# A decoder layer with 32 experts: output projection by rows, router inside it, other order and size of expert weight transfers

**Trace summary.** One profiled execution on the slowest core, in us unless ns is written; L12 is line 12 of the kernel. 1 busy time (PEld: TensorE's weight loads), 2 busy tenths in 40 slices (PEclk: granted clock), 3 DMA queues, 4 the chain that ended last, 5 costly groups with the idle time before them and its releaser, 6 DMA issues.

```text
span 1384.3 us, 20630 instructions
## 1 busy us (share of the span) xinstructions
PE 1306.0 (94%) x8039; PEld 748.6 (54%) x8039; DVE 503.4 (36%) x1125; ACT 151.6 (11%) x305; POOL 124.6 (9%) x225
## 2 busy tenths in 40 slices
PE   6999999989999999999999989999999999999996
PEld 4777787767776554444444444444444444444442
DVE  2223799995025322222222222322222322222222
ACT  1012343003116000000000000000000000000000
POOL 0000009940000000000000000000000000000000
PEclk9999999999999999999999999999999999999998
DMA  9953142173334999999999999999999999999993
GB/s 347 316 194 111 43 160 84 60 268 122 122 125 187 370 426 426 425 424 425 424 426 427 425 425 425 424 425 426 426 425 424 425 425 425 426 426 416 426 425 121
DMA packets 68222, 458.70 MB, mean 331 GB/s; under 512 B 11835, under 2 KB 14357, under 8 KB 35534
## 3 DMA queue, kind: packets, MB, share of 16 engines
q1 hardware_dynamic: 55765, 440.54, 77.0%
q10 hardware_dynamic: 8105, 13.08, 2.8%
q0 software_dynamic: 4320, 4.65, 1.0%
HBM read 464.03 MB, written 8.18 MB: 341 GB/s over the span
## 4 chain that ended last, share of the span: by engine, by line
PE 52%; DMA 46%; issue 1%; DVE 1%; ACT 0%; SPq 0%; ACTq 0%; DVEq 0%
DMA wbuf<-in_w 45%; PE bank L704 13%; PE bank L1005 13%; PE bank L836 9%; PE bank L973 4%; PE bank L1032 3%; PE bank L677 3%; PE bank L650 3%; DMA x_sb<-in_x_prompt 1%; PE bank L922 1%; PE bank L978 0%; PE bank L944 0%; PE bank L719 0%; PE bank L759 0%; PE bank L893 0%
## 5 line engine op out<-in xcount | busy, mean ns | idle before, releaser
L1005 PE MATMUL bank<-wbuf,reg 128*64 128x256 f32 x3968 | 464.3, 384 | 45.6 <-DMA wbuf<-in_w 43.8
L1005 PEld LDWEIGHTS bank<-wbuf,reg 128*64 128x64 f32 x3968 | 273.8, 137 | 283.2 <-issue 96.3
L1091 DVE TENSOR_TENSOR x_sb<-x_sb,bank 128x512 f32<-128x512 f32 (+1 forms) x260 | 166.7, 684 | 265.6 <-PE bank L973 261.5
L1032 PE MATMUL bank<-wbuf,reg 128*64 128x512 f32 x992 | 223.6, 598 | 0.5 <-ACT reg L622 0.5
L704 PE MATMUL bank<-reg,wbuf 128*128 128x288 f32 x768 | 190.1, 406 | 0.0
L704 PEld LDWEIGHTS bank<-reg,wbuf 128*128 128x128 f32 x768 | 144.4, 190 | 38.2
L1032 PEld LDWEIGHTS bank<-wbuf,reg 128*64 128x64 f32 x992 | 66.4, 136 | 155.8 <-issue 135.6
L973 PE MATMUL bank<-reg 64*128 64x512 f32 x496 | 139.8, 642 | 1.1 <-DVE reg L1447 1.1
L836 PE MATMUL bank<-reg,wbuf 128*128 128x288 f32 x512 | 126.8, 409 | 3.8 <-issue 3.8
L1192 DVE SCALAR_TENSOR_TENSOR reg<-reg,small 128x256 f32<-128x256 f32 x348 | 122.8, 429 | 0.0
L836 PEld LDWEIGHTS bank<-reg,wbuf 128*128 128x128 f32 x512 | 97.9, 192 | 31.1 <-issue 4.1
(11 more groups left out here) (204 smaller groups left out, 537.1 us busy)
## 6 DMA issues: line engine op xcount, KB each, us to landing
wbuf<-in_w SPq DMA_DIRECT2D x186, 2048.0 KB, 24.6
wbuf<-in_w_in SPq DMA_DIRECT2D x28, 1024.0 KB, 11.8
wbuf<-in_w_out SPq DMA_DIRECT2D x16, 1024.0 KB, 10.1
x_sb<-in_x_prompt ACTq DMA_DIRECT2D x4, 1024.0 KB, 6.1
h_rows<-reg ACTq DMA_DIRECT2D x2, 1024.0 KB, 4.7
out<-x_sb SPq DMA_DIRECT2D x4, 512.0 KB, 4.2
reg<-in_cache_k ACTq DMA_DIRECT2D x1, 1024.0 KB, 14.4
x_sb<-in_cache_v ACTq DMA_DIRECT2D x1, 1024.0 KB, 12.0
```

The lines of the kernel that those rows point to most:

```text
L1005: ins = pe.matmul(bank[b][BLK * half_:BLK * half_ + BLK, 0:256], xw[:, 2 * (k % 8) + k // 8, :], w[:, k, 256 * half_:256 * half_ + 256], s ...
L1032: ins = pe.matmul(bank[2 + part_][BLK * half_:BLK * half_ + BLK, :], hT[:, c % 2, c // 2, :], w[:, c, 1024 * half_ + 512 * part_:1024 * ha ...
L1091: return dve.tensor_tensor(out, a, b, ALU.add)
```

**Old kernel.**

| | us |
|---|---|
| median of 3 runs | 1388.4 |
| lowest, highest | 1384.89, 1391.83 |
| the profiled execution, own time | 1386.47 |
| its span in the profile | 1384.3 |
| TensorE busy (matmuls), share | 1306.0, 94% |
| VectorE busy, share | 503.4, 36% |
| mean granted clock | 0.994 |
| chain that ended last | PE 52%, DMA 46% |

**Reference program.**

```python
x = x + jnp.concatenate([c, o], axis=-1) @ w_out          # 2048 x 2048; c: conv half, o: attention half
h2 = rms_norm(x, norm2_g).reshape(B * T, D_MODEL)
y = x + hier_moe(h2, ...)
# hier_moe: top 1 of 4 groups, then top 2 of the 8 experts in it; 32 experts in all
g_prob = softmax(x2 @ w_rg + b_rg);  g_top, g_idx = top_k(g_prob, 1)
e_logits = (x2 @ w_re + b_re)                              # of the chosen group
e_top, e_loc = top_k(softmax(e_in), 2)
hdn = silu(xb @ w1[e]) * (xb @ w3[e])                      # w1, w3: 2048 x 512
out = hdn @ w2[e]                                          # w2: 512 x 2048, times the gate
```

**Patch.**

1. Output projection by rows: tokens are the stationary operand and 512 channels the moving one, in 128-token tiles; the 32 sample tokens go in four quadrants of a bank. VectorE adds each tile to `x` straight from the bank, so nothing is turned back. The router's turns and products of a tile are placed between later tiles of the projection.
2. The rows that are gathered for the experts are stored without their RMS factor, in another order of channels; the factor is carried to the step's slots (`rstd_of`) and put on at swish and gate.
3. Step 1 is always expert 1 (`STATIC = 2`), whether a token chose it or not. Its w1 and the first quarter of its w3 (5 MB) are loaded into further memory (`next_w`) as soon as the router's products are done. Each expert's first block comes in order of experts, and further blocks come after all of these.
4. From step 2 on (w1 of step 2 excepted) w1 and w3 come in one transfer of 4 MB each, issued when the whole buffer was used, and TensorE waits for all of it.

```diff
-            for b, done, count in ((2, yh_ps, KT), (0, y_ps, 12), (1, y_ps, KT)):
+            for b, done, count in ((2, half_ps, 10), (0, y_ps, Y_AT.index((1, 1)) + 1), (1, y_ps, 10)):
                 sp.wait_ge(done, count)
                 expert(b, 0, lambda c: None)
+            sp.wait_ge(lT_ps, 1)
+            for i, (b, c, size) in enumerate(((0, 0, 2), (0, 2, 2), (1, 0, 1))):
+                if i == 2:
+                    sp.wait_ge(xd_ps, 2)
+                    sp.wait_ge(x1_stored, 48)
+                sp.dma_start(next_w[i], weights(b, 1, c, size)).then_inc(next_in[i], 16)
             sp.wait_ge(steps_ready, 1)
             n = step_count(sp)
-            with sp.Fori(1, NSTEP) as s:
+            with sp.If(2 < n):
+                e = sp.value_load(steps_i[0:1, 2:3], min_val=0, max_val=NE - 1)
+                sp.wait_ge(w_free[0][1], 1)
+                sp.dma_start(view(wbuf[0], 0, 2 * CK * GC), weights(0, e, 0, 2)).then_inc(w_in_sem[0][0], 16)
+                sp.wait_ge(h1_ps, 1)
+                sp.dma_start(view(wbuf[0], 2 * CK * GC, 2 * CK * GC), weights(0, e, 2, 2)).then_inc(w_in_sem[0][0], 16)
+            freed(1, 1)(1)
+            sp.dma_start(view(wbuf[1], CK * GC, CK * GC), weights(1, 1, 1, 1)).then_inc(w_in_sem[1][0], 16)
+            freed(1, 1)(3)
+            sp.dma_start(view(wbuf[1], 2 * CK * GC, 2 * CK * GC), weights(1, 1, 2, 2)).then_inc(w_in_sem[1][2], 16)
+            expert(2, 1, freed(2, 1))
+            with sp.If(2 < n):
+                e = sp.value_load(steps_i[0:1, 2:3], min_val=0, max_val=NE - 1)
+                sp.wait_ge(h3_ps, 2)
+                sp.dma_start(wbuf[1][:, :], weights(1, e, 0, NCH)).then_inc(w_in_sem[1][0], 16)
+                expert(2, e, freed(2, 2))
+            with sp.Fori(3, NSTEP) as s:
                 with sp.If(s < n):
                     e = sp.value_load(steps_i[0:1, bass.ds(s, 1)], min_val=0, max_val=NE - 1)
-                    for b in range(3):
-                        expert(b, e, lambda c: sp.wait_ge(w_free[b][c] if c < NCH - 1 else (h1_ps, h3_ps, ye_ps)[b], s))
+                    for b in range(2):
+                        sp.wait_ge((h1_ps, h3_ps)[b], s)
+                        sp.dma_start(wbuf[b][:, :], weights(b, e, 0, NCH)).then_inc(w_in_sem[b][0], 16)
+                    expert(2, e, freed(2, s))
...
+            def rows_out(b, g, i, out, rows_):
+                w = view(wbuf[b], 0, CJ, 2 * GC)
+                t0, nt = TILES[i]
                 for k in range(CJ):
-                    ins = pe.matmul(bk(out, T), w[:, k, P * (m % 8):P * (m % 8) + P], mixT[:, rows_ + k, :],
-                                    start=(first and k == 0), stop=(k == CJ - 1), skip_group_check=True)
+                    if i < 2:
+                        ins = pe.matmul(bk(out, 512), mixT[:, rows_ + k, t0:t0 + nt], w[:, k, 512 * (g % 2):512 * (g % 2) + 512],
+                                        start=(k == 0), stop=(k == CJ - 1))
+                        continue
+                    for gg in range(2):
+                        q = 2 * (k % 2) + gg
+                        ins = pe.matmul(bank[out][32 * q:32 * q + 32, :], mixT[:, rows_ + k, TP:T],
+                                        w[:, k, 512 * gg:512 * gg + 512], start=(k < 2), stop=(k >= CJ - 2),
+                                        skip_group_check=True)
...
+            THEN = {(0, 1): ((0, 1), ()), (1, 0): ((2, 3), (0, 1)), (1, 1): ((4,), (2, 3)), (2, 0): ((5, 6), (4,)),
+                    (2, 1): ((7,), (5, 6)), (3, 0): ((8, 9), (7,))}
...
+                turns, products = THEN.get((g, i), ((), ()))
+                for f in turns:
+                    columns(f)
+                for f in products:
+                    logits(f)
+            columns(10)
+            logits(8)
+            logits(9)
+            columns(11)
+            logits(10)
+            logits(11).then_inc(lT_ps, 1)
...
-            link(dve.tensor_scalar(nblk[:, 0:1], nblk[:, 0:1], 1.0, None, ALU.max))
+            link(dve.tensor_scalar(nblk[:, 0, 0:STATIC], nblk[:, 0, 0:STATIC], 1.0, None, ALU.max))
```

More of the change, by code:

```diff
@@ L43 @@
 NONE = 8192
+STATIC = 2
 RC = 64
@@ L132, in hybrid_layer @@
         qg, kg = small[:, 24:25], small[:, 25:26]
-        g1, g2 = gains[:, 0:KT], gains[:, KT:2 * KT]
+        g1, g2, g2k = (gains[:, KT * i:KT * i + KT] for i in range(3))
         o = 0
@@ L173, in hybrid_layer @@
         PT = view(x_sb, 5120, 2, 512)
[L175 to L181, removed]
-        lT = view(reg, o, T)
-        xd = reg[:, o:o + 1024]
+        x1T = view(reg, 0, KT, T)
+        next_w = [view(reg, 0, 2 * CK * GC), view(reg, 2 * CK * GC, 2 * CK * GC)]
+        o = 4 * CK * GC
+        sq_junk = view(reg, o, 512)
+        xd = reg[:, o:o + 1024]
+        o += 1024
+        xw = view(reg, o, KT, BLK)
+        lT = view(reg, o, T)
+        o += 1024
+        g2w = reg[:, o:o + KT]
+        o = 2 * KT * T + (NH + NKV) * T + CJ * (PAST + TP) + CJ * NB * (PAST + TB) - 3 * D
+        assert 5 * CK * GC + KT <= o
+        xp = view(reg, o, 3, D)
+        ystage = reg[:, o:o + 1024]
         o += 1024
@@ L587, in _, with squares @@
-            act.wait_ge(outs, OUTS_MIX)
-            for f in range(1, 8, 2):
-                i, q = f // 4, f % 4
-                act.wait_ge(x1T_ps, f + 1)
-                act.activation(x1T[:, 4 * q:4 * q + 4, P * i:P * i + P], bk(4 + f % 4, 4, P), ACT.Copy).then_inc(x1T_a, 1)
+            act.wait_ge(outs, OUTS_MIX)
+            def squares(n):
+                g, i = X1_AT[n]
+                nt = TILES[i][1]
+                act.wait_ge(x1_part, n + 1)
+                if n:
+                    act.wait_ge(h2_ms, n)
+                act.activation(sq_junk[0:nt, :], x3[0:nt, i, 512 * g:512 * g + 512], ACT.Square,
+                               accum_out=misc[0:nt, 50 + 4 * i + g:51 + 4 * i + g]).then_inc(h2_ms, 1)
@@ new lines, in permuted, with columns @@
+            def permuted(n):
+                g, i = X1_AT[n]
+                nt = TILES[i][1]
+                act.activation(xp[0:nt, i, :].rearrange("t (k p) -> t k p", k=KT)[:, :, 32 * g:32 * g + 32],
+                               x3[0:nt, i, 512 * g:512 * g + 512].rearrange("t (p k) -> t k p", k=KT), ACT.Copy
+                               ).then_inc(xp_ready, 1)
+            def columns(f):
+                g, i = TURN_AT[f]
+                t0, nt = TILES[i]
+                act.wait_ge(x1T_ps, f + 1)
+                act.activation(x1T[:, 4 * g:4 * g + 4, t0:t0 + nt], bk(4 + f % 2, 4, nt), ACT.Copy).then_inc(x1T_a, 1)
@@ L593, in _ @@
+            for n in range(11):
+                squares(n)
+                permuted(n)
+                for f in {3: (1,), 4: (3,), 8: (5,), 9: (7,), 10: (9,)}.get(n, ()):
+                    columns(f)
+            columns(10)
+            squares(11)
             act.wait_ge(h2_sum, 1)
             act.activation(misc[:, 10:13], misc[:, 7:10], ACT.Sqrt, bias=eps, scale=1.0 / D).then_inc(h2_rt, 1)
-            act.wait_ge(h2_rec, 1)
-            act.wait_ge(outs, OUTS_MIX)
-            act.wait_ge(x1_part, 12)
+            permuted(11)
@@ L626, in swish @@
                 act.wait_ge(hg_ready, s + 1)
-                act.activation(h1s, bk(0, 256), ACT.Silu).then_inc(h1_sb, 1)
-            tokens_out(0, 0, xd_a)
-            tokens_out(0, 1, xd_v)
+                act.activation(h1s, bk(0, 256), ACT.Silu, scale=rstd_of[:, bass.ds(s, 1)]).then_inc(h1_sb, 1)
+            for part_ in range(2):
+                act.wait_ge(xd_ps, part_ + 1)
+                act.activation(xd[:, 512 * part_:512 * part_ + 512], bk(4 + part_, 512), ACT.Copy).then_inc(xd_sb, 1)
+            act.wait_ge(rows_ready, 1)
             swish(0)
@@ L828, in _ @@
                     values(n - 16)
-            def half_product(b, landed, m, out, rows_, first):
-                for c in range(NCH):
-                    pe.wait_ge(w_in_sem[b][c], landed)
+            def rows_out(b, g, i, out, rows_):
                 w = view(wbuf[b], 0, CJ, 2 * GC)
+                t0, nt = TILES[i]
                 for k in range(CJ):
-                    ins = pe.matmul(bk(out, T), w[:, k, P * (m % 8):P * (m % 8) + P], mixT[:, rows_ + k, :],
-                                    start=(first and k == 0), stop=(k == CJ - 1), skip_group_check=True)
+                    if i < 2:
[7 more added lines that the diff above has]
+                                        skip_group_check=True)
@@ L838, in half_product @@
                 return ins
             pe.wait_ge(o_sb, 10)
-            for m in range(KT):
-                pe.wait_ge(proj_sb, 4 + 24 + m % 4 + 1)
-                if m >= 4:
-                    pe.wait_ge(yh_sb, m - 3)
-                half_product(1 + m // 8, 48, m, m % 4, CJ, True).then_inc(yh_ps, 1)
-                if m == 3:
+            for n, (g, i) in enumerate(HALF_AT):
+                if n in (0, 5):
+                    for c in range(NCH):
```

(144 more changed lines are left out.)

298 lines of the change are left out of this document (110 added, 188 removed).

**After the run.** The kernel needs nearly the same time, 0.37% less.

The changed kernel took 1383.8 us (median of 15 runs, 1377.9 to 1384.6) against 1387.1 us before (15 runs): a ratio of 0.9963, with a 95% interval of 0.9950 to 0.9976. The profiled execution took 1383.5 us, with a span of 1381.5 us. Again 31 steps ran, so expert 1 had tokens and no step was added.

What follows compares the result with a forecast made beforehand. Transfers were taken to bound the 30 steps after the first. The sum was 3 us less by the stream, 5 us more by the whole-w1 wait, less a few us if larger rows move faster: 1385 us, range 1372 to 1397.

Steps and rivals of the forecast that it cites:

- no clear change: Whole kernel: the case that the time stays the same, given 0.42, against 0.34 for faster and 0.24 for slower.
- The transfers bound the later steps, and TensorE waits for w1: Expert steps after the first: six 2 MB transfers take 29.7 us a step, TensorE needs 27.9 us and idles before w1 and w3.
- Expert 0 starts 4 us earlier, near 444 us: Projection and router: 7 us more inside, 16.1 us to the router's sums shrink to about 5; expert 0 near 444, not 448.23.
- 5 MB loaded early would be worth 12.3 us, but can't be used: Early load: w3 of step 2 must wait for step 1, near 489, so the queue runs dry about 14 us from 476.
- The stream gains 2 to 3 us: Weight transfers: w1 of step 3 goes out near 510 us, where before the stream reached it near 513; gain 2 to 3 us.
- Larger rows might move faster, by a few us that no row prices: Weight transfers: a possible gain of a few us if larger rows move faster, priced by no row of the profile.
- A whole w1 lands 4.9 us after its first half, and that is lost once, at the end: Later steps: TensorE waits for one 4 MB w1 transfer and runs 4.9 us later against the stream, once, at the end.
- The way to slower: expert 1 without a token, a 32nd step: Step 1, always expert 1: if no token chose it, 32 steps run, 29.7 us more, 1415 us; slower overall had 0.24.

**Why the prediction was right: a head start, and three size effects that nearly cancel.**

The time came out at 1383.8 us against a forecast of 1385 (1372 to 1397), in the case that had been held likeliest, no clear change (0.42). The main cause of the measured gain of 0.37% is TensorE's earlier start into the expert stage, by the projection by rows with the router inside: that part alone, with the early load undone and w1 and w3 in halves again, took 1379.9 us, a ratio of 0.9956 (0.9940 to 0.9972), where the whole change has 0.9963 (0.9950 to 0.9976). The transfers of step 1 start there when TensorE has used the first half of expert 0's w1, at 447.3 us instead of 452.1; after that they hardly rest in either kernel, and the stream of weights stays 5.0 us ahead. The rest of the change added nothing to it on balance. Point by point:

- **The transfers bound the later steps, and TensorE waits for w1.** Held. In all eight kernels the span ended 43.9 to 44.3 us after the landing of the last w1 (whole or first half) that TensorE waits for, whatever was changed before.
- **Expert 0 starts 4 us earlier, near 444 us.** This step was mis-sized for the profiled execution: it started at 446.3, 1.9 us earlier. The projection ended 7.9 us later than before, at 422.1 (forecast 7 us), and from there to the router's sums it took 6.8 us instead of 16.1 (forecast 5 us). The forecast left out a wait and the clock. VectorE's sums for the layer norm kept TensorE idle for 3.2 us up to 332.9 us, and the granted clock was 0.66 between 330 and 340 us and 0.50, the 1.2 GHz level, between 428 and 432 us. In the kernel with the projection and the router alone TensorE waited the same 3.2 us, but the clock was 1.00 between 330 and 340 us; the projection ended there at 419.0 us, 3.1 us sooner, and expert 0 started at 443.6, although the clock fell there too, to 0.66 between 430 and 440 us. So the projection came out 7.9 us longer in one execution and 4.7 us in the other. Why the clock fell at 330 us in one of them and not in the other is open. Five other kernels with the same instructions up to there started expert 0 between 442.8 and 446.1 us.
- **5 MB loaded early would be worth 12.3 us, but can't be used.** Held for the changed kernel, and tested: with the early load held back to 450 us, and nothing else undone, the kernel took 1382.5 us, ratio 0.9960 (0.9943 to 0.9978), the same within the noise. The transfers rest for 11 us between 480 and 500 us in the changed kernel and don't without the early load. In both, w3 of step 2 goes out at 492.5 to 493.0 us (forecast near 489) and w1 of step 3 at 512.5 to 512.8 us (forecast near 510), since both overwrite a buffer that TensorE has to finish with first. In the changed kernel only the first of these two waits held the stream back: when w1 of step 3 went out, w2 of step 2 was still landing, up to 517.1 us. And the early load isn't worth nothing everywhere: with w1 and w3 issued and freed by halves it put the stream 2.1 us further ahead (the times, with ratios of 0.9932 and 0.9956, differ by no more than the noise).
- **The stream gains 2 to 3 us.** It measured 2.9 us after step 3. But it is the rest of a larger head start and not a gift of the early load: with w1 and w3 issued and freed by halves, the stream was 5.0 us ahead without the early load, and 7.1 us with it. Moving and freeing whole buffers takes 4.2 us of the 7.1 again, of which 1.2 us are a later start of expert 0 in that execution. So the size was right in part by luck: the forecast had it from w1 of step 3, near 510 us instead of near 513, but that wait did not hold the stream back.
- **Larger rows might move faster, by a few us that no row prices.** They do: a step went from 30.23 to 30.04 us, 4.9 us from step 3 to the end. With w1 and w3 put back into two transfers of 2 MB each, still issued and waited for by the whole buffer, the time was 1387.0 us. From step 10 to step 30 a step took 29.98 to 30.01 us in the three kernels with 4 MB transfers, and 30.15 to 30.17 us in the five with 2 MB, whether these were issued by halves or by the whole buffer. So it is the transfer's size that shortens the step, by 0.14 to 0.19 us, and not its later issue. The packets agree: one of 32 KB took 1223.3 ns and two of 16 KB 1234.4, and there are 16 such pairs a step on each DMA engine, 0.18 us. (Between the kernels these means vary, 615.0 to 617.2 ns and 1223.3 to 1225.9 ns.) The Trainium skill, "DMA: Bandwidth & Descriptors", section "Bandwidth", gives a floor of about 10.5 ns for a packet, measured on small transfers that GpSimd issued; the 11.1 ns for one packet less, in transfers that SyncE issued, are near it. The forecast's sum needed this term to come out below the time before, and put it at "a few us" without a row: that it measured 4.9 us was luck.
- **A whole w1 lands 4.9 us after its first half, and that is lost once, at the end.** Held. With w1 and w3 in two transfers of 2 MB and a wait for each half instead of for both, the time fell from 1387.0 to 1380.6 us; the landing that TensorE waits for came 7.1 us sooner, of which 4.8 us are the half and 2.3 us a larger lead of the stream in that execution.
- **The way to slower: expert 1 without a token, a 32nd step.** It didn't come; 31 steps ran.

So the forecast's sum (3 us less by the stream, 5 us more by the wait for the whole w1, a few us less by larger rows) agrees with the measured 2.9 less, 4.9 more and 4.9 less in the profiled executions. The 4 MB transfers don't pay here: on the kernel before, alone, they made it slower, 1394.7 us (ratio 1.0059, 1.0040 to 1.0079), and the changed kernel with halves all through took 1378.7 us (0.9932, 0.9912 to 0.9953) against its own 0.9963 (0.9950 to 0.9976). Those last two intervals touch, so that the second gain is not beyond doubt; in the two profiles the w1 that TensorE waits for landed at 1332.3 and 1337.3 us, and 1.2 us of these 5 are an earlier start of expert 0.

**What to carry to other kernels.**

When transfers bound a loop and the buffers are full, loading something early can only move the gap: ask which buffer the next transfer overwrites and when its reader is done, not how long the queue was idle. Here 5 MB, 12 us of transfers, gained nothing where a buffer was freed as a whole, and 2 us of lead where it was freed by halves. The size of a transfer has three effects that have to be summed together: fewer packets (a gain of 0.14 to 0.19 us of a 30 us step here), a later start for the reader (half a buffer, once), and a later release of the buffer. Look for the last landing that the bounded engine waits for; if the rest of the program after it is constant, every part of a change can be priced by what it does to that landing.

**What the runs showed of the hardware.**

- **The 16 parts of a transfer drift apart.** Each transfer ends with 16 increments of its semaphore. For the last w2 of the kernel before they came between 1349.7 and 1364.7 us, 15 us apart; two were last (1364.4 and 1364.7), the next at 1361.1. The spread grows from 3.5 us at step 2. In the changed kernel it stops at 6 to 7 us, and again two parts are last (1356.4 and 1356.8, the rest up to 1353.5). Where transfers go out by a whole buffer and are waited for whole, the spread stays at 7.3 us or less in the expert stage of all the kernels; where TensorE waits by halves it is 11 to 15 us at the last step. It does not set the length of a step: from step 10 on, with 2 MB transfers, that is 30.15 us both in the kernel that waits for both halves, with a spread of 6 us, and in the one that waits for each, with 11 us. The Trainium skill, "DMA: Bandwidth & Descriptors", section "Latency and other measured facts", says that two of the engines (7 and 15) are usually slower than the rest, and puts it, as a guess, down to transfers that GpSimd issues. Two late parts would fit, but the weights are issued by SyncE (GpSimd issues the gather of each step), and which engines the two parts are no run here shows.
- **Small transfers pay for large ones ahead of them.** The store of 1 MB of rows that the gather reads landed in a median of 4.7 us before, with no weights ahead of it, and 15.9 us in the changed kernel, where it goes out behind the last of expert 0's weights and the early weights of expert 1; with the early load held back it still took 11.9 us, behind expert 0's weights alone. The gather of step 1's tokens took 15.6 us behind a 4 MB transfer, in the kernel before with w1 and w3 in such transfers, and a median of 10.5 us in the kernel before. They are issued by ScalarE and GpSimd, the weights by SyncE. The Trainium skill, "DMA: Bandwidth & Descriptors", section "Issuing engines are not separate DMA queues", says that all of them share the same 16 engines and interleave; the traces agree. The two lines, before and after:

```profile
h_rows<-reg ACTq DMA_DIRECT2D x2, 1024.0 KB, 4.7
```

```profile
x_rows<-reg ACTq DMA_DIRECT2D x2, 1024.0 KB, 15.9
```

- **The granted clock separates the runs of one kernel.** Of the changed kernel's 15 runs, the nine at a mean granted clock of 0.986 to 0.988 took 1383.5 to 1384.6 us, and the six at 0.990 to 0.993 took 1377.9 to 1382.0 us. The profiled execution is one of the nine (0.987), with its two slow stretches before expert 0; whether the others of the nine were slow there too no trace shows.
